# A trunk layer on eight cores: the first tile's weights rounded on their way into the on-chip ring, and the order of its first stages

## The diff under test

The DRAM to DRAM rounding stays for the six slots of `w_down` (`d`), one after each of previous tiles 1 to 6. For the other 28 slots, tile 0 takes them straight from `w_f` into the ring, rounded on the way, by GpSimd's queue (`cast`), and SyncE's queue then stores the ring's buffer to `w_d` (`keep`), from where later tiles load it. A ring buffer that held such a slot is free for the next one only after its store has landed too. The casts come in GpSimd's order behind the norms of the previous tiles. The rows of `w_d` are 4160 elements apart, not 4096. In tile 0 the state-space input x_B goes ahead of v, on all engines, and its way through DRAM moves from ScalarE's queue to SyncE's; the loads of each previous tile's turned input are issued one tile later in SyncE's order, ahead of the next store.

```diff
@@ -89,7 +89,8 @@
     out = nc.dram_tensor("out", [NTOK, D], F32, kind="ExternalOutput").ap()
-    w_d = nc.dram_tensor("w_d", [NSLOT, 128, 4096], BF16).ap()
+    w_d = nc.dram_tensor("w_d", [NSLOT, 128, 4160], BF16).ap()
     xt_d = nc.dram_tensor("xt_d", [2, 4, 128, 8, 64], BF16).ap()
...
@@ -372,8 +374,8 @@
         count_bank(("bias", h), V_bias, 4 * h + 4)
+    count_load(("wB", 0), E_x, 4 * NTILES + 4)
     count_v_loads(0)
-    count_load(("wB", 0), E_x, 4 * NTILES + 4)
     for i in range(NTILES):
@@ -386,9 +388,8 @@
         if i == 6:
-            count_v(0)
-        if i == 7:
             count_xB(NTILES)
+    count_v(0)
     count_bank(("sw",), V_s, s_start(5))
@@ -457,6 +458,33 @@
             count_glu(tt + 1)
+    def weight(key):
+        return SLOT_NO[key[0:1] + key[2:]]
+    def converted(key):
+        return key[1] == 0 and key[0] != "d"
+    def refill(engine, key):
+        n = load_no[key]
+        if n >= NRING:
+            s_free, v_free = used_by[n - NRING]
+            engine.wait_ge(s_free, v_free)
+            last = key_of[n - NRING]
+            if converted(last):
+                engine.wait_ge(C[weight(last)], 16)
+    key_of = {n: key for key, n in load_no.items()}
+    landed, n_landed = {}, {}
+    for n, key in key_of.items():
+        s = (L_c if converted(key) else L_w)[n % NRING]
+        n_landed[s.name] = n_landed.get(s.name, 0) + 16
+        landed[key] = s, n_landed[s.name]
     def slot(key):
@@ -510,27 +538,36 @@
         sync.dma_start(out=dcol[0:16, :], in_=k_d[:, :]).then_inc(L_ws, 16)
-        for i in range(NTILES):
+        def chunks_out(i, XT):
+            sync.wait_ge(A_xt, 4 * i + 4)
+            if i >= 2:
+                sync.wait_ge(L_u, 128 * (i - 1))
+            sync.dma_start(out=xt_d[i % 2].rearrange("j p s c -> p j (s c)"), in_=XT[:, :, :]).then_inc(S_xt, 16)
+        def chunks_in(i, U):
+            sync.wait_ge(S_xt, 16 * (i + 1))
+            if i:
+                sync.wait_ge(L_u, 128 * i)
+            if i >= NU:
+                sync.wait_ge(E_R, 4 * (i - NU) + 4 if i < NTILES else 4 * 5)
+            for s in range(8):
+                sync.dma_start(out=U[16 * s:16 * s + 16, :, :],
+                               in_=xt_d[i % 2, :, :, s, :].rearrange("j (g h) c -> h (j g) c", h=16)).then_inc(L_u, 16)
+        for i in range(NTILES + 1):
             if i + 2 < NTILES:
...
                     load_x(0, b)
-            sync.wait_ge(A_xt, 4 * i + 4)
-            if i >= 2:
-                sync.wait_ge(L_u, 128 * (i - 1))
-            sync.dma_start(out=xt_d[i % 2].rearrange("j p s c -> p j (s c)"), in_=XT_prev[:, :, :]).then_inc(S_xt, 16)
-            sync.wait_ge(S_xt, 16 * (i + 1))
             if i:
-                sync.wait_ge(L_u, 128 * i)
-            if i >= NU:
-                sync.wait_ge(E_R, 4 * (i - NU) + 4)
-            for s in range(8):
-                sync.dma_start(out=U_prev[i][16 * s:16 * s + 16, :, :],
-                               in_=xt_d[i % 2, :, :, s, :].rearrange("j (g h) c -> h (j g) c", h=16)).then_inc(L_u, 16)
-            if i == 5:
+                chunks_in(i - 1, U_prev[i - 1])
+            if i < NTILES:
+                chunks_out(i, XT_prev)
+            if i == 6:
                 sync.wait_ge(V_tab, 1)
@@ -543,31 +580,35 @@
                            in_=k_dt[:, :, 128 - 16 * s:256 - 16 * s]).then_inc(L_T, 16)
+        chunks_out(NTILES, XT_own(0))
+        chunks_in(NTILES, U_own(0))
         def load(tt, *what):
             key = (what[0], tt) + what[1:]
-            n, s = load_no[key], SLOT_NO[what]
-            if n >= NRING:
-                s_free, v_free = used_by[n - NRING]
-                sync.wait_ge(s_free, v_free)
-            if tt == 0:
+            s = SLOT_NO[what]
+            refill(sync, key)
+            if tt < 2:
                 sync.wait_ge(C[s], 16)
             size = SLOTS[s][1]
-            sync.dma_start(out=slot(key)[:, 0:size], in_=w_d[s, :, 0:size]).then_inc(L_w[n % NRING], 16)
-        sync.wait_ge(E_kt, 8)
-        sync.wait_ge(A_O, 1)
-        load(0, "v", 0)
-        load(0, "v", 1)
-        load(0, "wB")
+            sync.dma_start(out=slot(key)[:, 0:size], in_=w_d[s, :, 0:size]).then_inc(landed[key][0], 16)
+        def keep(*what):
+            key = (what[0], 0) + what[1:]
+            s = SLOT_NO[what]
+            sync.wait_ge(*landed[key])
+            size = SLOTS[s][1]
+            sync.dma_start(out=w_d[s, :, 0:size], in_=slot(key)[:, 0:size]).then_inc(C[s], 16)
+        keep("wB")
+        keep("v", 0)
+        keep("v", 1)
         sync.wait_ge(V_om, 1)
         sync.dma_start(out=gfb, in_=norm_f_g.partition_broadcast(128)).then_inc(L_gb2, 16)
-        sync.wait_ge(E_x, 4 * NTILES)
         for h in range(6):
-            load(0, "f", h)
-        load(0, "glu")
+            keep("f", h)
+        keep("glu")
         for tt in range(NTILES):
@@ -577,18 +618,23 @@
                     load_x(tt + 1, b)
+            take = load if tt else (lambda _, *what: keep(*what))
             for half in range(2):
-                load(tt, "mA", half)
-                load(tt, "mB", half)
-            for h in range(2):
-                load(tt, "wo", h)
+                take(tt, "mA", half)
+                take(tt, "mB", half)
+            take(tt, "wo", 0)
+            if tt:
+                take(tt, "wo", 1)
             if tt < LAST:
-                for h in range(2):
-                    load(tt + 1, "v", h)
+                load(tt + 1, "v", 0)
+            if tt == 0:
+                take(tt, "wo", 1)
+            if tt < LAST:
+                load(tt + 1, "v", 1)
                 load(tt + 1, "wB")
             for fc in range(6):
-                load(tt, "g", fc)
-                load(tt, "u", fc)
+                take(tt, "g", fc)
+                take(tt, "u", fc)
             for h in range(2):
@@ -652,32 +698,38 @@
                                     op0=ALU.mult).then_inc(P_hb, 1)
-            if i == 0:
-                convert(("v", 0), ("v", 1), ("wB",))
-            elif i == 1:
-                convert(("f", 0), ("f", 1), ("f", 2))
-            elif i == 2:
-                convert(("f", 3), ("f", 4), ("f", 5), ("glu",))
+            if 1 <= i <= 6:
+                convert(("d", (i - 1) // 3, (i - 1) % 3))
+            if i == 2:
                 g.wait_ge(V_mr, 1)
...
                 g.memset(T_all[0:16, :, :], 0.0).then_inc(P_T, 1)
-            elif i == 3:
-                convert(*[(k, half) for half in range(2) for k in ("mA", "mB")], ("wo", 0))
-            elif i == 4:
-                convert(("wo", 1), ("g", 0), ("u", 0))
-            elif i == 5:
-                convert(("g", 1), ("u", 1), ("g", 2))
-            elif i == 6:
-                convert(("u", 2), ("g", 3), ("u", 3))
-            else:
-                convert(("g", 4), ("u", 4), ("g", 5), ("u", 5))
+        def cast(*keys):
+            for what in keys:
+                key = (what[0], 0) + what[1:]
+                s = SLOT_NO[what]
+                refill(g, key)
+                size = SLOTS[s][1]
+                g.dma_start(out=slot(key)[:, 0:size], in_=w_f[s, :, 0:size]).then_inc(landed[key][0], 16)
         for b in range(4):
             norm(n_norm1(0, b))
-        convert(*[("d", 0, i) for i in range(3)])
-        for b in range(4):
+        cast(("f", 1))
+        g.wait_ge(E_kt, 8)
+        g.wait_ge(A_O, 1)
+        cast(("wB",), ("v", 0), ("v", 1))
+        g.wait_ge(E_x, 4 * NTILES)
+        cast(("f", 0), ("f", 2))
+        v_rstd(0, 0)
+        cast(("f", 3), ("f", 4))
+        for b in range(1, 4):
             v_rstd(0, b)
-        convert(*[("d", 1, i) for i in range(3)])
+        cast(("f", 5), ("glu",))
+        cast(("mA", 0), ("mB", 0), ("mA", 1), ("mB", 1), ("wo", 0))
         for tt in range(NTILES + 1):
@@ -690,11 +742,17 @@
                     norm(n_norm1(tt + 1, b))
+            if tt == 0:
+                cast(("wo", 1))
             for b in range(4):
                 norm(n_norm2(tt, b))
+            if tt == 0:
+                cast(("g", 0), ("u", 0))
             if tt < LAST:
...
                     v_rstd(tt + 1, b)
+            if tt == 0:
+                cast(*[(k, fc) for fc in range(1, 6) for k in "gu"])
     def pe_program(pe):
...
@@ -849,10 +907,9 @@
             if i == 6:
-                for b in range(4):
-                    v_block(0, b)
-            if i == 7:
                 own_xB(0)
+        for b in range(4):
+            v_block(0, b)
         free(("sw",))
@@ -1012,10 +1069,7 @@
             i = NTILES + tt
-            if tt == 0:
-                a.wait_ge(S_xt, 16 * i)
-            else:
-                a.wait_ge(E_mA, 8 * tt)
+            a.wait_ge(E_mA, 8 * tt)
             for j in range(4):
@@ -1028,8 +1082,6 @@
                 a.wait_ge(L_u, 128 * i)
-                if tt == 0:
-                    a.wait_ge(E_R, 4 * 5)
             for s in range(s0, s0 + 4):
@@ -1153,11 +1205,11 @@
```

(23 more changed lines are left out.)

## The computation

```python
D_MODEL = 1024; BATCH = 4; SEQ = 8192; FFN_HIDDEN = 2816
def hybrid_layer(x, ...):
    h = rms_norm(x, norm1_g)
    proj = h @ w_in                                  # 1024 -> 4608
    u_a, v_a, x_b, g_a, g_b = split(proj, [1024, 1024, 512, 1024, 1024])
    y_a = gmlp_mixer(u_a, v_a, ...)                  # gelu(u) * (W_s layer_norm(gelu(v)) + b), blocks of 128 tokens
    y_b = s5_mixer(x_b, ...)                         # state space, then GELU and GLU
    merged = sigmoid(g_a) * (y_a @ w_branch_a) + sigmoid(g_b) * (y_b @ w_branch_b)
    x = x + merged @ w_out
    h2 = rms_norm(x, norm2_g)
    return x + (silu(h2 @ w_ffn_gate) * (h2 @ w_ffn_up)) @ w_ffn_down

def s5_mixer(xb, ...):                               # the carry (h_re, h_im) runs through the whole sequence
    u = xb.reshape(bsz, length // CHUNK, CHUNK, S5_GROUPS, S5_GROUP_DIM)
    ...
    (_, ys) = lax.scan(step, (h0, h0), u)
    y = gelu(ys)
    return y * sigmoid(y @ w_glu + b_glu)

out = rms_norm(hybrid_layer(x), norm_f_g)            # float32 in and out
```

## The kernel as it stood

| | |
|---|---|
| time, median of 3 runs | 2403.14 us (2403.13 to 2651.28) |
| profiled execution: time, span | 2403.55 us, 2402.0 us (core 6) |
| spans of the 8 cores | 2381.7 to 2402.0 us |
| busy over the span | TensorE 82%, VectorE 47%, ScalarE 28%, GpSimd 10% |
| chain that ended last | TensorE 67%, DMA 11%, VectorE 5% |
| first projection of a previous tile starts | 38.7 us |
| first matmul of own tile 0 (v) | 461.0 us |
| tile 0's `f` ends, merge (`mA`) starts | 598.8 us, 625.9 us |
| tile 0's gate and up matmuls start, its down matmuls end | 703.5 us, 807.0 us |
| converting DMAs issued | 24.5 to 506.4 us, 34 of them |

### One profiled run, no edit

One profiled execution on the slowest core, in us unless ns is written; L12 is line 12 of the kernel. 1 busy time (PEld: TensorE's weight loads), 2 busy tenths in 40 slices (PEclk: granted clock), 3 DMA queues, 4 the chain that ended last, 5 costly groups with the idle time before them and its releaser, 6 DMA issues.

```text
span 2402.0 us, 34040 instructions; the slowest of 8 cores (2381.7 to 2402.0 us)
## 1 busy us (share of the span) xinstructions
PE 1963.1 (82%) x10980; PEld 949.1 (40%) x10980; DVE 1132.4 (47%) x2083; ACT 667.6 (28%) x1131; POOL 240.8 (10%) x389
## 2 busy tenths in 40 slices
PE   2122434628699999999999999999999999899997
PEld 1000223414344444444444444444444444344443
DVE  7400154638546365445636462637174536354522
ACT  4212321212241333144214411441234134213211
POOL 4313220000100010011001000100010001000000
PEclk9555665658899999999999999999999999899999
DMA  9888798543355545454466536553655565445333
GB/s 178 149 109 159 144 131 155 157 83 107 112 156 160 201 168 166 150 213 164 133 182 209 162 115 193 195 174 119 198 193 163 151 198 173 141 141 202 132 123 114
DMA packets 176698, 376.59 MB, mean 157 GB/s; under 512 B 114096, under 2 KB 126768, under 8 KB 147760
## 3 DMA queue, kind: packets, MB, share of 16 engines
q1 hardware_dynamic: 98048, 324.07, 41.4%
q0 software_dynamic: 2448, 33.56, 11.2%
q10 hardware_dynamic: 76032, 16.79, 3.6%
HBM read 378.31 MB, written 62.13 MB: 183 GB/s over the span
## 4 chain that ended last, share of the span: by engine, by line
PE 67%; DMA 11%; DVE 5%; issue 5%; SPq 4%; ACT 4%; another core or an unknown queue 2%; ACTq 1%; POOL 1%; DVEq 0%; POOLq 0%
PE ps L955 13%; PE ps L799 12%; PE ps L931 11%; PE ps L938 11%; DMA xt_d<-arena 7%; PE ps L912 5%; PE ps L890 4%; SPq L531 4%; DMA arena<-xt_d 2%; PE ps L897 2%; PE ps L740 2%; PE ps L731 2%; PE ps L789 1%; DMA arena<-x_prev 1%
## 5 line engine op out<-in xcount | busy, mean ns | idle before, releaser
L799 PE MATMUL ps<-arena 128*128 128x512 bf16 x1536 | 344.8, 383 | 5.4 <-DVE arena L1464 4.7
L931 PE MATMUL ps<-arena 128*128 128x512 bf16 x1408 | 338.0, 384 | 1.5 <-ACT arena L1004 1.5
L938 PE MATMUL ps<-arena 128*128 128x512 bf16 x1408 | 333.1, 379 | 0.0
L740 PE MATMUL ps<-arena 128*128 128x512 bf16 x512 | 135.3, 431 | 235.6 <-ACT arena L1004 235.6
L955 PE MATMUL ps<-arena 128*128 128x512 bf16 x1408 | 305.2, 379 | 0.0
L975 ACT ACTIVATE arena<-arena 128x1024 bf16<-128x1024 f32 x160 | 168.8, 1055 | 387.4 <-DMA arena<-x_prev 205.6
L626 POOL TENSOR_TENSOR arena<-arena 128x1 f32<-128x1 f32 x160 | 51.3, 320 | 2123.4 <-ACT arena L975 1878.8
L1672 DVE TENSOR_TENSOR arena<-arena,ps 128x512 bf16<-128x512 f32 x176 | 120.6, 686 | 244.7 <-PE ps L938 187.6
L1213 ACT ACTIVATE arena<-ps 128x512 f32<-128x512 f32 x176 | 104.4, 597 | 468.8 <-PE ps L931 434.0
L799 PEld LDWEIGHTS ps<-arena 128*128 128x128 bf16 x1536 | 149.6, 99 | 184.5 <-issue 16.0
L938 PEld LDWEIGHTS ps<-arena 128*128 128x128 bf16 x1408 | 138.0, 98 | 167.1 <-issue 1.6
(11 more groups left out here) (148 smaller groups left out, 2086.6 us busy)
## 6 DMA issues: line engine op xcount, KB each, us to landing
arena<-w_d SPq DMA_DIRECT2D x216, 1024.0 KB, 6.2
w_d<-w_f POOLq DMA_DIRECT2D x27, 1024.0 KB, 24.3
arena<-w_d SPq DMA_DIRECT2D x40, 512.0 KB, 5.2
arena<-x_prev SPq DMA_DIRECT2D x32, 512.0 KB, 12.4
arena<-x_own SPq DMA_DIRECT2D x32, 512.0 KB, 7.7
out<-arena SPq DMA_DIRECT2D x32, 512.0 KB, 2.9
arena<-w_d SPq DMA_DIRECT2D x16, 768.0 KB, 6.2
xt_d<-arena SPq DMA_DIRECT2D x8, 512.0 KB, 21.7
```

The costliest lines, as they stand in the source:

```text
L740: t = pe.matmul(bank(key), w[:, k, j * 128:(j + 1) * 128], hTa[:, k, :], start=(k == 0), stop=(k == 7))
L799: t = pe.matmul(bank(key), w[:, k, i * 128:(i + 1) * 128], hTa[:, k, :], start=(k == 0), stop=(k == 7))
L931: t = pe.matmul(bank(key), w[:, k, ff * 128:(ff + 1) * 128], hTb[:, k, :], start=(k == 0), stop=(k == 7))
L938: t = pe.matmul(bank(key), w[:, k, ff * 128:(ff + 1) * 128], hTb[:, k, :], start=(k == 0), stop=(k == 7))
```

## Measured

Change in run time: -6.6%.

The changed kernel takes 2245.85 us (median, 2238.44 to 2260.61) against 2406.54 us of the kernel before beside it: the ratio is 0.9344, 95% interval 0.9277 to 0.9411, so some 157 us of 2403. Some executions of every kernel run slower throughout, with a lower TensorE clock on some of the cores, and all ratios here leave them out. The profiled execution took 2250.89 us; its slowest core (4) has a span of 2248.9 us, all cores 2199.7 to 2248.9 us.

The account below looks back on a forecast made before the run. The prediction took the previous tiles' stretch as bound by the DMA engines and later tiles by TensorE. 190 us gained there less 75 given back in tile 0 made 115 us off: 2288 us, range 2215 to 2365.

Parts of the forecast that it names:

- The early stretch is bound by the DMA engines: Previous tiles' stretch, up to first own matmul at 461 us: DMA-bound; own casts start near 250 us, not 440, gaining 190.
- A preceding tile was put at 20 to 30 us: Previous tiles without the 28 roundings: the chain through ScalarE, TensorE and VectorE left over, estimated at 20 to 30 us each.
- Tile 0 gives back 75 us: First own tile: the 28 slots now stand before its matmuls, so it takes 420 us, some 75 us longer.
- a few us: Tile 0: putting the state-space input ahead of v hides a few us.
- A slot was priced: Tile 0: each of 28 slots costs 7.9 us of DMA, and 3 more for its store, about 300 us in all.
- the bare first latency that was forecast: Tile 0: gate and up casts wait behind the second norm, so their first latency is bare; no separate size given.
- Later tiles do not change: Tiles after tile 0: bound by TensorE, so their time does not change.
- The strongest way to the slower side: Tile 0: casts at their latency, 28 times 22 us, ending near 890 us; total 2485 us; chance of slower 0.06.

## Afterwards

### Why the forecast of 2288 us went the right way and gave the gain too small

**The main cause of the gain, 157 us or 0.0656 of the time before.** In the kernel before, the weights' rounding from float32 to bf16, DRAM to DRAM, filled the DMA engines while a core worked through the preceding rows, and each preceding tile had to send its projection through DRAM in that crowd: such a store landed after 21.7 us (median), and after 5.4 us in the changed kernel. With 28 of 34 slots taken out, the first own matmul came at 282.9 us in place of 460.8. Two runs show that it is the roundings and not the new order. With these roundings put back beside the changed kernel, into a tensor that nothing reads, the first own matmul came at 498.5 us, and the kernel took 2456 us (one run) where the kernel before took 2392. With the roundings alone moved in the kernel before, its order kept, it came at 286.9 us. The Trainium skill says, in "Trainium Kernel Development and Optimization" (Key Constraints), that DMAs from SyncE's, ScalarE's and GpSimd's queues all run on the same 16 DMA engines and interleave; the traces agree, as a store on SyncE's queue took 41.70 us among GpSimd's roundings and 3.88 to 12.68 us without most of them.

**But moving them is not enough.** What is taken out of the early stretch has to be done in the first own tile. With the roundings moved there and nothing else changed, the kernel took 0.9921 of the time before, and with them also held back to a ring buffer's turn and x_B (the state-space input) ahead of v, 0.9704. The full change, which rounds straight into the ring, took 0.9344. So of the 157 us, some 87 (0.9704 less 0.9344, some 21 us either way) hang on the bytes' way: with the round trip through DRAM the matmuls waited 83 us for weights. And with v put back ahead of the state-space input, the changed kernel took 0.9511, so some 40 us hang on the order (some 18 either way; the trace has 27 by the down stage). These shares are no sum of independent parts: the late place alone is worth 19 us, with the other parts of the change 157.

**The steps of the forecast.**

- *The early stretch is bound by the DMA engines, and becomes 190 us shorter, the own weights starting near 250 us.* It held: SyncE's loads of them started at 441.1 us before, all but one of GpSimd's casts at 256.2 or later after, 185 us earlier, and the DMA engines' busy time up to there fell by 188 us (0.85 of 441 to 0.73 of 256). The evidence that the forecast took for it, a busy share of 82 to 91% in stretches of 60 us, would not have been enough: from 120 to 180 us the changed kernel has 88% and TensorE works 35 us where it worked 12. A preceding tile was put at 20 to 30 us; their stores are issued 18 to 23 us apart between 103 and 205 us.
- *Tile 0 gives back 75 us.* This is the term that was mis-sized. From these times to the end of the down stage it took 366 us before and 392 after: 26 us given back. (From the first own matmul, where the forecast's 346 us began, it took 365 after: 19 us.) So the sum is 185 less 26, 159 us off, where the forecast had 190 less 75, 115 us.
  - The order of x_B and v was put at "a few us". With it undone the kernel lost about 40. x_B's way through DRAM and back was bare before (its store took 21.32 us to land, and TensorE was at 13.74 us in the 60 from 480 us on); now the store takes 3.22 us and the way lies under v's matmuls. That store stood behind three roundings of w_down issued at 505 us, which the change moved too.
  - A slot was priced by the DRAM to DRAM rounding, 7.9 us of all DMA engines. GpSimd's DMA queue took 269 us for 33.56 MB before and 225 us after (10.0% of 2248.9), with 28 of the 34 slots cast into the ring. With the same slots rounded in DRAM, late and paced, it was 248 us (10.7% of 2319.3), so about half of this saving came with the target and half with the place.
  - The cost that did come has another shape than the bare first latency that was forecast: one pause of 44.6 us in the gate stage (gate and up matmuls). There the store of tile 1's state-space input landed after 39.18 us amid seven casts issued between 464 and 498 us, where it took 3.81 us in the kernel before. With the further casts made to wait for this input, the store took 3.68 us and the gate stage was 16.5 us shorter.
- *Later tiles do not change.* They did not: 1633 and 1639 us from tile 0's down stage to the end.
- *The strongest way to the slower side: casts run at their latency, 16 us and 6 for the store, 28 times in a row.* The two latencies together were even longer, 15.7 and 12.6 us, and yet this did not come about: from 256 to 587 us 27 casts were issued, 12.7 us apart on the mean, so two or more were under way at a time in the five buffers.

What stays open: how much of the 40 us is x_B's order and how much GpSimd's, which had to be changed with it; how the step from 0.9921 to 0.9704 divides between the pacing and the order, which were changed together; what moving w_down's roundings is worth by itself; and whether the 16 us from holding back casts are real in the time, as the intervals touch (0.9277 and 0.9344) though the stages in the trace do differ.

### What to carry to other kernels

A preparation that seems to cost nothing, because it runs on a queue of its own, is paid by every small transfer that shares the DMA engines: look for a chain whose waits are small stores and loads with landing times several times those of a quiet stretch. The share that the DMA engines are busy does not tell a harmful crowd from a harmless one; the landing times do. Moving the bulk to a place where the matmuls need it paid in full only where it was paced (here by five ring buffers), the small transfers went ahead of it, and the matmuls did not wait for a store to DRAM and a load from there; unpaced and in the old order, it moved the crowd to the next small transfer, and 19 us of the 157 were left. Put latency-critical small transfers ahead of the bulk in program order, and look again in the new profile for the next one that stands behind it.

### What the runs showed of the hardware

A transfer of 512 KB that landed in 3.2 to 4 us where few roundings were in flight took 25 to 47 us in the midst of GpSimd's rounding DMAs.

The issue of a small load is held up by such a crowd too. In the kernel before, one issue on SyncE's queue took 35.4 us, where the median is 0.49. With 20 roundings issued within 11 us, and two more 25 us ahead of them, one issue on ScalarE's queue took 103 us, and ScalarE computed nothing in the 120 us from 360 us on; that it had work to do then is not shown, as its next instruction needed TensorE, which waited for this same load.

From issue to landing, a rounding of 1 MB showed no clear dependence on its target when paced: 13.4 to 18.4 us (medians of five kernels) with the ring as target, of which the changed kernel has 15.7, and 16.7 with DRAM; in the crowd of the kernel before it was 24.3, and 48.9 where nothing held the roundings back. The time that GpSimd's DMA queue took for all of them was lower with the ring: 219 to 229 us in four kernels, 248 with DRAM paced, 265 and 269 with DRAM unpaced.

TensorE's granted clock was 0.50, its lower level of 1.2 GHz, in the two stretches of 60 us in which it stood for that load and did nothing, and 0.72 on the mean of the next 60 us, of which it worked 31.
